# Reordering the first half-product pair of a two-level ConvFFN: copies before the gated row, the pair's filter before the next pair's remainders

### What does this kernel compute?

```python
def conv_ffn(x, w_up, conv_w, conv_b, w_down, buf):
    up = x @ w_up
    padded = jnp.concatenate([buf.astype(up.dtype), up], axis=1)
    h = conv_b + padded[:, 0:T] * conv_w[0]
    for j in range(1, CONV_W):
        h = h + padded[:, j:j + T] * conv_w[j]
    val, gate = jnp.split(h, 2, axis=-1)
    out = (jax.nn.silu(gate) * val) @ w_down
    return out, padded[:, -(CONV_W - 1):]
```

### What does the change do?

Only the order of instructions on ScalarE and VectorE changes, and only around pair 2; the operations are the same. On ScalarE the casts of S4 and A22 of pair 2 move behind the copies of P10 and P11; in the stage of pair 2 the casts of T40 and T41 and the copies U40 and U41 come before the gated row of pair 1, and the casts of pair 3's S1, A12 and S4 come behind the first filter tap. On VectorE pair 2's remainder of A12 moves behind those of T10 and T11; the gated row's remainder moves from ahead of pair 3's sums S3 and S2 to behind the addition `c22(j, 1)`; T40's and T41's remainders follow the sums; and the first filter pass of pair 2, `conv(2, 0)`, comes before the remainders of pair 3's S1, A12, S4 and A22, where three of these stood ahead of it.

```diff
--- before.py
+++ after.py
@@ -1357,7 +1357,7 @@
                     high("T21")
                     high("T31")
                     evacuate_tile(j, 1)
-                    for w in todo[3:]:
+                    for w in todo[3:5]:
                         hi(w)
                 elif kind == "up":
                     after = before[0] == "down"
@@ -1369,6 +1369,8 @@
                     take(j, "P11", "P11", 0, 2, 7)
                     if j == PLAIN:
                         high("T11")
+                        for x in ("S4", "A22"):
+                            hi(("combo", j, x))
                     if nxt[0] == "up" and not after and j > PLAIN:
                         hi(todo[0])
                     if after:
@@ -1379,25 +1381,34 @@
                     if j == PLAIN:
                         hi(todo[0])
                     take(j, "U21", "P61", 1, 2, 7)
+                    if j == PLAIN:
+                        high("T40")
+                        high("T41")
+                        take(j, "U40", "P50", 1, 1, 6)
+                        act.wait_ge(cache_out[1], 16 * j)
+                        take(j, "U41", "P51", 1, 3, 7)
+                        gated_hi(j - 1)
+                        hi(todo[1])
+                        hi(todo[2])
+                        take(j, "C120", "P30", 0, 1, 6)
+                        act.wait_ge(cache_out[0], 16 * j)
+                        take(j, "C121", "P31", 0, 3, 7)
+                        tap(j, 0)
+                        for w in todo[3:6]:
+                            hi(w)
+                        tap(j, 1)
+                        hi(todo[6])
+                        continue
                     if j - 1 != held_row:
                         gated_hi(j - 1)
                     if nxt[0] == "up" and after:
                         hi(todo[0])
-                    if j == PLAIN:
-                        high("T40")
-                        high("T41")
                     if nxt[0] == "up":
-                        if j > PLAIN:
-                            hi(todo[1])
+                        hi(todo[1])
                         take(j, "U40", "P50", 1, 1, 6)
                         act.wait_ge(cache_out[1], 16 * j)
-                        if j == PLAIN:
-                            hi(todo[1])
-                        else:
-                            hi(todo[2])
+                        hi(todo[2])
                         take(j, "U41", "P51", 1, 3, 7)
-                        if j == PLAIN:
-                            hi(todo[2])
                         hi(todo[3])
                         hi(todo[4])
                     else:
@@ -2638,15 +2649,35 @@
                     low("T21")
                     low("T31")
                     low_up(k, "S1")
-                    low_up(k, "A12")
+                elif kind == "up" and j == PLAIN:
+                    conv(j - 1, 1)
+                    low("T10")
+                    low("T11")
+                    for x in ("A12", "S4", "A22"):
+                        low_up(j, x)
+                    low_up(k, "A11")
+                    gate(j - 1)
+                    add_up(k, "S3")
+                    add_up(k, "S2")
+                    low("T40")
+                    low("T41")
+                    c22(j, 0)
+                    low_up(k, "S3")
+                    c22(j, 1)
+                    gated_lo(j - 1)
+                    c11(j, 0)
+                    c11(j, 1)
+                    add_up(k, "S1")
+                    add_up(k, "S4")
+                    low_up(k, "S2")
+                    c21(j, 0)
+                    c21(j, 1)
+                    conv(j, 0)
+                    for x in ("S1", "A12", "S4", "A22"):
+                        low_up(k, x)
                 elif kind == "up":
                     if before[0] == "up":
                         conv(j - 1, 1)
-                        if j == PLAIN:
-                            low("T10")
-                            low("T11")
-                            low_up(j, "S4")
-                            low_up(j, "A22")
                         if k:
                             low_up(k, "A11")
                         gate(j - 1)
@@ -2657,9 +2688,6 @@
                             low_up(k, "A11")
                         add_up(k, "S3")
                         add_up(k, "S2")
-                    if j == PLAIN:
-                        low("T40")
-                        low("T41")
                     c22(j, 0)
                     if k:
                         low_up(k, "S3")
```

### What does the profiler show before the change?

One profiled execution on the slowest core, in us unless ns is written; L12 is line 12 of the kernel. 1 busy time (PEld: TensorE's weight loads), 2 busy tenths in 40 slices (PEclk: granted clock), 3 DMA queues, 4 the chain that ended last, 5 costly groups with the idle time before them and its releaser, 6 DMA issues.

```text
span 1202.6 us, 24076 instructions
## 1 busy us (share of the span) xinstructions
PE 1170.7 (97%) x9718; PEld 1128.5 (94%) x9718; DVE 815.5 (68%) x1493; ACT 507.9 (42%) x850; POOL 174.7 (15%) x145
## 2 busy tenths in 40 slices
PE   9999999999899999999999999999999999999996
PEld 8988889998788999999999999999999999999995
DVE  6995767557887557798637863686458743886556
ACT  5411212336755446665314541455135422554335
POOL 5210000100000244200210021001200120001453
PEclk9999999999999999999999999999999999999999
DMA  8431323518344411411372127222731265122512
GB/s 300 118 118 50 89 79 120 178 59 223 118 117 171 177 36 47 132 37 46 98 261 84 49 64 279 100 56 55 248 123 55 61 202 181 37 73 54 195 41 101
DMA packets 84815, 139.31 MB, mean 116 GB/s; under 512 B 26360, under 2 KB 52504, under 8 KB 84696
## 3 DMA queue, kind: packets, MB, share of 16 engines
q1 hardware_dynamic: 84704, 137.77, 35.9%
HBM read 97.89 MB, written 40.03 MB: 115 GB/s over the span
## 4 chain that ended last, share of the span: by engine, by line
PE 82%; DVE 11%; ACT 3%; issue 2%; DMA 1%; POOL 0%; SPq 0%; POOLq 0%; DVEq 0%; ACTq 0%
PE psum L1928 32%; PE psum L1900 15%; PE psum L1612 13%; PE psum L1631 6%; PE psum L2011 4%; PE psum L1689 4%; PE psum L1601 1%; DMA st<-in_xT 1%; DVE R L2527 1%; PE psum L1742 1%; DVE R L2733 1%; PE psum L1724 1%; DVE wl L2575 1%; DVE XL L2162 1%; PE psum L1737 1%
## 5 line engine op out<-in xcount | busy, mean ns | idle before, releaser
L1928 PE MATMUL psum<-XH,wh 128*128 128x258 f32 x640 | 181.3, 283 | 1.7 <-ACT ub L1310 1.4
L1928 PE MATMUL psum<-XH,wl 128*128 128x258 f32 x640 | 181.0, 283 | 0.0
L1928 PE MATMUL psum<-TR,wh 128*128 128x258 f32 x640 | 180.9, 283 | 0.0
L1928 PE MATMUL psum<-XL,wh 128*128 128x258 f32 x640 | 179.9, 282 | 0.0
L1560 POOL TENSOR_TENSOR wl<-raw,wh 128x512 fp32r<-128x512 f32 (+2 forms) x36 | 57.7, 1608 | 567.9 <-ACT wh L1259 557.2
L1928 PEld LDWEIGHTS psum<-XH,wh 128*128 128x128 f32 x640 | 121.0, 189 | 2.3 <-issue 2.3
L1900 PE MATMUL psum<-AH,wl 128*128 128x344 f32 x384 | 123.1, 320 | 0.0
L1900 PE MATMUL psum<-AL,wh 128*128 128x344 f32 x384 | 123.1, 320 | 0.0
L1900 PE MATMUL psum<-AH,wh 128*128 128x344 f32 x384 | 122.9, 320 | 0.0
L1928 PEld LDWEIGHTS psum<-XL,wh 128*128 128x128 f32 x640 | 121.5, 190 | 0.1
L1928 PEld LDWEIGHTS psum<-XH,wl 128*128 128x128 f32 x640 | 120.9, 189 | 0.0
(11 more groups left out here) (399 smaller groups left out, 2801.7 us busy)
## 6 DMA issues: line engine op xcount, KB each, us to landing
raw<-in_w_up SPq DMA_DIRECT2D x44, 512.0 KB, 4.0
ub<-rscr SPq DMA_DIRECT2D x16, 516.0 KB, 4.9
rscr<-ub SPq DMA_DIRECT2D x16, 516.0 KB, 3.3
raw<-in_w_dn SPq DMA_DIRECT2D x32, 256.0 KB, 3.3
raw<-in_w_units SPq DMA_DIRECT2D x15, 512.0 KB, 4.9
fscr<-st SPq DMA_DIRECT2D x10, 516.0 KB, 2.9
R<-in_xT SPq DMA_DIRECT2D x8, 516.0 KB, 6.7
RS<-rscr SPq DMA_DIRECT2D x8, 516.0 KB, 4.5
```

The lines of the kernel that those rows point to most:

```text
L1928: ins = nc.tensor.matmul(psum[:, bank, 0:QW], a[:, k * P:(k + 1) * P], x, start=(start and p_ == 0), stop=(stop and p_ == 2), skip_group_c ...
```

### What were the times without the change?

| | before |
|---|---|
| time, median of 3 runs | 1205.6 us (1204.09 to 1205.73) |
| span of the profiled execution | 1202.6 us |
| PE (TensorE) busy | 1170.7 us, 97% |
| DVE (VectorE) busy | 815.5 us, 68% |
| ACT (ScalarE) busy | 507.9 us, 42% |
| POOL (GpSimd) busy | 174.7 us, 15% |
| granted TensorE clock | 9 tenths or more in all 40 slices |
| share of the chain that ended last | PE 82%, DVE 11%, ACT 3% |

### What did the forecast say?

The prediction took TensorE as the limit to the end. It kept 1.1 + 0.6 = 1.7 us, so 1205.6 - 1.7 = 1203.9 us, range 1202.0 to 1205.7.

### Did it help?

About level: a run takes 0.34% more time than it did.

| | before | changed |
|---|---|---|
| median, 5 runs each | 1205.6 us (1204.09 to 1206.76) | 1209.78 us (1207.98 to 1210.05) |
| ratio, 95% interval | | 1.0034 (1.0023 to 1.0044) |
| span of the profiled execution | 1202.6 us | 1206.2 us |
| TensorE: first matmul of pair 2 to first matmul of the first down-projection | 522.91 to 588.35, 65.4 us | 523.08 to 591.88, 68.8 us |

The change made the kernel slower by 4.2 us; 1209.78 us lies above the range of the prediction. In the profiles nearly all of it, 3.4 of 3.6 us, arises inside pairs 2 to 4; outside them the two traces show nearly the same waits.

What follows compares the result with a forecast made beforehand.

Steps and rivals of the forecast that it cites:

- The slower end that it named: Pairs 2 and 3: four remainders between the filters meet late ScalarE casts; second filter some 4 us later, about 1208.2 us; slower 0.07.
- The 1.4 us wait on ScalarE's copy: Pair 2: the copy moves ahead of the gated row, ready about 2 us before TensorE needs it, so the wait goes.
- the first filter comes earlier: Pair 2's first filter on VectorE moves ahead of three more remainders and gains the 1.14 us too: 3.0 us earlier.
- the second would give part back: Pair 2's second filter gains only 1.1 us, so TensorE, up to 3 us ahead, loses part to new waits in pair 3.
- 1.7 us as kept: TensorE, to the end: 1.1 us from the second filter plus 0.6 us estimated slack in pair 3, with no later waits.
- the wait of 1.5 us at pair 3's P60: Pair 3: TensorE's 1.5 us wait ended with copies at 551.69 needing pair 2's first filter, forecast 3.0 us earlier.
- VectorE's idle 1.14 us ahead of the gated row's remainder: VectorE, pair 2: this idle of 1.14 us would be filled by the new order.
- The first accumulator copy: ScalarE, pair 2: two of four weight casts ahead of it now follow it, so TensorE's wait of about 0.45 us goes.
- T10's remainder: VectorE, pair 2: it comes one 0.6 us step earlier, so TensorE's wait falls from 0.4 to 0.3 us.
- the 2.3 us beside them: Pair 2 as a whole: it should end about 2.3 us earlier on TensorE.

### Why the prediction of 1203.9 us was wrong

**The main cause: one remainder was also the release of a weight buffer.** The change moved pair 2's A12 remainder on VectorE behind a filter and two other remainders, from 527.8 to 533.1 us. That remainder is the last reader of a raw weight buffer, and pair 3's first 512 KB load into it was issued 5.2 us later for it (533.77 against 528.53). It took 3.6 us, so ScalarE stood idle for 5.1 us at the cast of pair 3's A11. The copy U21 stood behind that cast, and TensorE waited 4.6 us for the copy ahead of P51, which adds to the accumulator that U21 is copied from. With this one remainder put back in the changed kernel, the time was 1205.84 us (ratio to before 1.0006, 0.9996 to 1.0015). With this one remainder moved in the kernel before, it was 1208.55 us (1.0024, 1.0012 to 1.0036). The changed kernel took 1209.78 us. In the changed kernel with the cast of A11 moved behind the copies, TensorE waited 6.1 us five groups later instead, ahead of P40, for VectorE's addition c22, and the time was 1210.92 us: the late load holds VectorE as well as ScalarE.

**The step that failed.** The prediction treated the A12 remainder as work of 0.6 us whose move only brings the T10 remainder forward by one place. It traced what waits for each moved result on TensorE, ScalarE and VectorE, and didn't trace the queue of loads, where `raw_used`, the wait ahead of each weight load, names this remainder. It missed the same release once more: pair 3's A12 remainder moved behind pair 2's first filter (from 546.9 to 554.0 us), the first load of pair 4 was issued at 554.70 and not 547.56, and ScalarE stood idle for 4.4 us at the cast ahead of the copy that TensorE waited 0.8 us for. The slower end that it named, 1208.2 us, lay near the measured time by luck: its cause was another, remainders between two filters meeting late casts, and no working was given for its 4 us.

**The half clock was no part of the sum.** Behind the wait of 4.6 us, matmuls of 258 columns started 0.21 us apart, not 0.12, from 538.42 to 541.78: 16 starts in 3.36 us, an estimated 1.4 us more than at full clock. The granted clock in four-microsecond stretches of the changed kernel shows it (columns: stretch, length, busy time and count of PE, PEld, DVE, ACT, POOL, then granted clock, DMA share, GB/s):

```profile
534.00:538.00 4.00, 0.00 (x0) 0.00 (x0) 0.94 (x2) 0.58 (x2) 0.00 (x0) 1.00 0.77 171
538.00:542.00 4.00, 3.58 (x17) 3.61 (x18) 2.56 (x4) 3.08 (x7) 0.00 (x0) 0.57 0.39 99
542.00:546.00 4.00, 4.00 (x36) 4.00 (x36) 4.00 (x6) 1.85 (x4) 0.00 (x0) 1.00 0.01 4
```

The ledger from pair 2 to the down-projection: waits before 0.3 + 0.4 + 1.4 + 1.5 = 3.6 us, changed 4.6 + 0.8 + 0.2 + 0.2 = 5.8 us, so 2.2 more, and 1.4 for the clock: 3.6, against 3.4 measured between the two traces.

**The 1.4 us wait on ScalarE's copy was no gain to be had there.** It stood ahead of P30 in pair 2, and the prediction took it out of the sum. With only ScalarE's new order of copies (its casts of pair 3's S1, A12 and S4 left in place) the kernel took 1205.17 us (0.9998, 0.9989 to 1.0008): the wait on the copy went, and 1.5 us on VectorE's addition c22 came, because P40, two groups later, needs that addition, and VectorE began it at 542.91 us, no earlier than before (542.51). The first wait had hidden the second.

**The place of the filter.** The prediction saw that the first filter comes earlier and that the second would give part back, and still counted 1.7 us as kept. With the A12 remainder put back, the wait of 1.5 us at pair 3's P60 fell to 1.1 us, but new ones of 1.1 us ahead of P50 and 0.2 us later came. From pair 2 to the down-projection TensorE took 66.4 us against 65.4, so the mechanism gave back more than it gained. Two reasons are measured in that kernel. The forecast had VectorE's idle 1.14 us ahead of the gated row's remainder filled; with that remainder moved away VectorE idled 2.10 us instead, until the second weight load landed at 539.1. So, reckoned from the start of pair 2, the first filter began 0.8 us earlier and not 3.0, and the second ended 1.0 us later and not 1.1 us earlier. And pair 3's A12 remainder, behind the first filter, again made a load late: issued at 552.58, it let ScalarE cast at 556.57, just ahead of the copy that pair 3's P50 waits for, which accounts for up to 0.5 us of that 1.1 us wait. Whether the filter's place would gain with both of these remainders left where they were was not tried.

**What held.** The first accumulator copy came earlier (526.34 against 527.22) and its wait, 0.3 us in the profile where the prediction had 0.45, vanished. T10's remainder was ready one place earlier, and its wait fell from 0.4 to 0.2 us. The two belong together: with A12's remainder put back, and with ScalarE's order alone, the first wait vanished too but the one on T10's remainder grew to 0.9 us. The terms written for pair 2, 0.45, 0.1 and 1.4 us, come to some 2.0 us and not to the 2.3 us beside them; the forecast time did not use that sum.

What stays open is the difference between 2.9 us for the A12 remainder moved alone and 4.1 us for the whole change, by their ratios. The two intervals overlap (1.0012 to 1.0036, and 1.0023 to 1.0044), and from pair 2 to the down-projection the two traces differ by 0.3 us only (68.5 and 68.8). The other moves, tried together, gave a ratio of 1.0006 with an interval that holds 1, so the difference may be theirs or none. For ScalarE's new order of copies alone no cost was resolved.

The Trainium skill, page "PSUM — Partial Sum Buffer", section "Engine vs sequencer instructions", states that the ScalarE and VectorE queues are strictly first in, first out. By that rule a cast that waits for a load holds every copy behind it, and the traces agree: idle 5.13 us at the cast, the copy right behind it at 537.95.

### What carries over to other kernels?

Before moving an instruction, list all that its semaphore releases, buffers and loads included, and not only who reads its result. A remainder that is the last reader of a staging buffer starts the next load, and its place decides when weights arrive for an engine that runs in order. A wait of TensorE is worth its length only if the next operand is ready too: look two or three groups on for the next engine that would release late.

### What did the runs show of the hardware?

The granted TensorE clock fell to half at the end of a single long wait in the middle of a busy stretch. It did so in all three kernels with a wait of over 4 us in pair 2 (4.60, 4.43 and 6.06 us), and in none of the three whose waits there were at most 1.5 us. In the first two the clock was still whole through the wait and fell within 0.5 us of the first matmul behind it; in the third it fell earlier, with 0.61 granted from 547.0 to 547.5 us while the wait went on to 548.19. With only the A12 remainder moved, the stretch from 538 to 542 us was granted 0.71 and the next 0.86:

```profile
538.00:542.00 4.00, 2.50 (x12) 2.53 (x13) 1.83 (x2) 1.88 (x4) 0.00 (x0) 0.71 0.70 136
542.00:546.00 4.00, 4.00 (x32) 4.00 (x31) 3.77 (x5) 3.59 (x7) 0.00 (x0) 0.86 0.00 0
```

So such a wait cost more than its own length: 4.6 us of waiting came with an estimated 1.4 us lost in slow matmuls behind it, and 6.06 us with an estimated 2.5 us. The Trainium skill, page "TensorE: Matmul & The Clock Gate", Part 1, section "What's actually happening", states that the engine's clock gate has two states, 1.2 GHz when TensorE is idle and 2.4 GHz when it is busy. The starts agree: by an estimate from the page's 1.2 GHz, 258 columns take 0.215 us; the starts were 0.21 to 0.22 us apart, and the share of 0.57 is an average over a stretch of four microseconds that holds both levels.

Of two weight loads issued close together the second took longer to land: 5.4 us in the changed kernel, issued 1.85 us behind the first, against 3.5 us before, when it was issued 6.3 us behind it. The first was no slower for it (3.6 us, before 3.7); the small stores between them took 3.5 us, before 3.0.
